# Head logits interleaved with half steps of the K projection in a sparse attention layer

**Profile.** The page is one execution under the profiler, slowest core; times in us unless marked ns, Lnnn a source line. Parts: engine busy times, 40 slices in busy tenths (PEclk is TensorE's granted clock), DMA queues, the critical chain, the costliest instruction groups (busy, mean ns, idle before and its releaser), DMA issues.

```text
span 186.9 us, 2864 instructions; the slowest of 8 cores (185.9 to 186.9 us)
## 1 busy us (share of the span) xinstructions
PE 178.8 (96%) x970; PEld 151.3 (81%) x970; DVE 127.3 (68%) x321; ACT 127.8 (68%) x227; POOL 115.9 (62%) x72
## 2 busy tenths in 40 slices
PE   7799999999989999999999999999999999999980
PEld 7588888898768888888888888999878878889960
DVE  1455832369878988778898978915367888696453
ACT  4377775475587678876687787249638889998460
POOL 2222200070792968899949999539993787899900
PEclk9999999999999999999999999999999999999999
DMA  5999999958992555648657069995546564691003
GB/s 126 261 335 328 341 348 295 363 166 211 305 250 70 162 174 153 166 73 274 184 89 250 1 170 297 328 309 193 159 146 235 196 204 168 232 334 75 0 4 112
DMA packets 13871, 37.79 MB, mean 202 GB/s; under 512 B 1808, under 2 KB 4496, under 8 KB 13856
## 3 DMA queue, kind: packets, MB, share of 16 engines
q1 hardware_dynamic: 13712, 37.34, 64.5%
q10 hardware_dynamic: 144, 0.26, 0.4%
HBM read 34.39 MB, written 0.52 MB: 187 GB/s over the span
## 4 chain that ended last, share of the span: by engine, by line
PE 90%; DMA 3%; ACT 2%; DVE 1%; issue 1%; SPq 0%; DVEq 0%; ACTq 0%
PE banks L642 20%; PE banks L644 20%; PE banks L643 20%; PE banks L775 8%; PE banks L947 4%; PE banks L932 4%; PE banks L921 3%; DMA first_b<-x_first 3%; PE banks L730 1%; PE banks L729 1%; PE banks L719 1%; PE banks L715 1%; PE banks L713 1%; PE banks L796 1%; PE banks L797 1%; ACT banks L1065 1%
## 5 line engine op out<-in xcount | busy, mean ns | idle before, releaser
L553 POOL TENSOR_TENSOR wlo<-wraw,whi 128x1024 fp32r<-128x1024 f32 x18 | 43.0, 2401 | 18.2 <-ACT whi L986 18.2
L642 PE MATMUL banks<-whi,xh 128*128 128x512 f32 x72 | 28.1, 391 | 0.0
L644 PE MATMUL banks<-whi,xl 128*128 128x512 f32 x72 | 28.0, 390 | 0.0
L643 PE MATMUL banks<-wlo,xh 128*128 128x512 f32 x72 | 28.0, 389 | 0.0
L986 ACT ACTIVATE whi<-wraw 128x1024 fp32r<-128x1024 f32 x20 | 20.8, 1052 | 6.5 <-DMA wraw<-units 6.5
L553 POOL TENSOR_TENSOR more_lo<-more_raw,more_hi 128x1024 fp32r<-128x1024 f32 x9 | 21.4, 2394 | 5.2 <-ACT more_hi L986 5.2
L642 PE MATMUL banks<-xh,whi 128*128 128x512 f32 x52 | 20.5, 395 | 0.0
L643 PE MATMUL banks<-xl,whi 128*128 128x512 f32 x52 | 20.3, 390 | 0.0
L644 PE MATMUL banks<-xh,wlo 128*128 128x512 f32 x52 | 20.3, 390 | 0.0
L1107 ACT ACTIVATE junk_low<-key,cand 128x512 bf16<-128x512 f32 (+1 forms) x16 | 13.3, 829 | 6.7 <-DVE cand L1351 4.9
L1107 ACT ACTIVATE junk_high<-key,cand 128x512 bf16<-128x512 int16 (+1 forms) x16 | 12.3, 770 | 5.6 <-DVE cand L1351 4.2
(11 more groups left out here) (237 smaller groups left out, 469.3 us busy)
## 6 DMA issues: line engine op xcount, KB each, us to landing
wraw<-units SPq DMA_DIRECT2D x24, 512.0 KB, 5.1
more_raw<-units SPq DMA_DIRECT2D x9, 512.0 KB, 5.3
rows<-x_rows SPq DMA_DIRECT2D x8, 512.0 KB, 16.2
xraw<-xT SPq DMA_DIRECT2D x6, 512.0 KB, 11.1
whi_raw<-units SPq DMA_DIRECT2D x4, 512.0 KB, 6.7
adm<-admit SPq DMA_DIRECT2D x2, 512.0 KB, 5.1
iqraw<-w_iq_tables SPq DMA_DIRECT2D x1, 532.0 KB, 19.5
iqraw<-w_iq SPq DMA_DIRECT2D x1, 520.0 KB, 17.5
```

The costliest lines, as they stand in the source:

```text
L553: g.tensor_tensor(unit_lo(n), unit_raw(n), unit_hi(n).bitcast(F32), ALU.subtract).then_inc(S["w_lo"], 1)
L642: mm(acc, lh, rh, start=first, stop=False)
L643: mm(acc, lh, rl_, start=False, stop=False)
L644: return mm(acc, ll, rh, start=False, stop=last)
```

**Starting point.**

- median of 3 runs: 189.58 us (189.21 to 189.9)
- profiled execution: 188.74 us, span 186.9 us on the slowest core, 185.9 to 186.9 over the cores
- granted TensorE clock: 0.992 to 0.999 of full speed
- TensorE matmuls: busy 178.8 us, 96%
- VectorE: busy 127.3 us, 68%
- ScalarE: busy 127.8 us, 68%
- GpSimd: busy 115.9 us, 62%
- chain of waits that ended last: TensorE 90%, DMA 3%, ScalarE 2%, VectorE 1%

**Task.**

```python
xn = rms_norm(x, norm_pre_g)                      # x: 1024 x 1024
proj = xn @ w_in
(h, b_gate, c_gate, z_conv, q, k, v, z_attn, q_idx, k_idx, w_idx) = split(proj)
# q, k, v: 8 heads x 64; q_idx: 4 heads x 64; k_idx: one head of 64; rotary on the first quarter
...
logits = jnp.einsum("bqhd,bsd->bqhs", qib, k_idx) * (IDX_DIM ** -0.5)
score = jnp.einsum("bqh,bqhs->bqs", wb * (IDX_HEADS ** -0.5), jax.nn.relu(logits))
score = jnp.where(admissible[None], score, -jnp.inf)
_, sel = lax.top_k(score, 256)
...
att = softmax(where(valid, q . k[sel] * HEAD_DIM ** -0.5, -inf)); o = att @ v[sel]
y = concat([conv_branch, o * silu(z_attn)]) @ w_out
x = x + rms_norm(y, norm_post_g)
```

**Change tried.** Between the logit products stands now one half step of K each, from logits(2) on. The norm's two groups of transposes stand one and a half steps and one step earlier in TensorE's order. ScalarE rounds each late half of K's weights ahead of the copy of the norm that it followed, and unit 4 ahead of all relus; the copy of the row norm follows the relu of logits(1) instead of logits(3). GpSimd forms the head weights `wI` before the remainder of the index key's second half. The DMA queue gets the late halves before it waits for the index key, and unit 4 and the rest of the rotary tables before it waits for the index queries.

```diff
--- before.py
+++ after.py
@@ -476,15 +476,17 @@
                 sp.dma_start(unit_raw(3)[:, THIRD], t_in["third"]).then_inc(unit_loaded[3], 16)
                 for t in range(4, TILES):
                     load_rows(t)
+                for n in (2, 3):
+                    sp.dma_start(unit_raw(n)[:, FOURTH], t_in["fourth"][n - 2]).then_inc(second_loaded[n], 16)
                 sp.wait_ge(S["ki_sum"], 2)
                 sp.dma_start(ks[0:RH, :], kk[RH:ROT, :]).then_inc(S["ki_swapped"], 16)
                 sp.dma_start(ks[RH:ROT, :], kk[0:RH, :]).then_inc(S["ki_swapped"], 16)
-                for n in (2, 3):
-                    sp.dma_start(unit_raw(n)[:, FOURTH], t_in["fourth"][n - 2]).then_inc(second_loaded[n], 16)
+                load_unit(4)
+                for a, table in enumerate((rotC, rotS)):
+                    sp.dma_start(table[ROT:P, :], t_in["rot"][a][ROT:P, :]).then_inc(S["tables_loaded"], 16)
 
                 sp.wait_ge(S["iq_psum"], 1)
                 sp.dma_start(adm[:], t_in["admit"]).then_inc(S["adm_loaded"], 16)
-                load_unit(4)
                 load_unit(5)
                 load_unit(6)
 
@@ -503,8 +505,6 @@
                         of, to = 2 * ROT * b + ROT * r, HD * r
                         sp.dma_start(Kf[to:to + ROT, b, :], rotG[of:of + ROT, :]).then_inc(k_back[b], 16)
 
-                for a, table in enumerate((rotC, rotS)):
-                    sp.dma_start(table[ROT:P, :], t_in["rot"][a][ROT:P, :]).then_inc(S["tables_loaded"], 16)
                 sp.dma_start(xg[:], t_in["own_T"]).then_inc(S["xg_loaded"], 16)
                 sp.dma_start(taps[:], t_in["taps"]).then_inc(S["taps_loaded"], 16)
                 gather_k(0)
@@ -582,9 +582,6 @@
 
             halo = rstd[:, TILES - 2:TILES - 1]
             pool.wait_ge(S["k2_lo"], 2)
-            pool.wait_ge(S["ki_hi"], 2)
-            g.tensor_tensor(kiH[HD:P, HALF:SEQ], kk[0:HD, HALF:SEQ], kiH[0:HD, HALF:SEQ].bitcast(F32), ALU.subtract).then_inc(S["ki_rest"], 1)
-            pool.wait_ge(S["ki_rest"], 1)
             pool.wait_ge(S["iq_ready"], 1)
             pool.wait_ge(S["rstd_ready"], 1)
             g.tensor_scalar(wI[:], w_raw[:], own, own, ALU.mult, ALU.mult).then_inc(S["wI_ready"], 1)
@@ -598,6 +595,11 @@
             for n in (2, 3):
                 pool.wait_ge(*unit_is_hi(n))
                 g.tensor_tensor(unit_lo(n)[:, FOURTH], unit_raw(n)[:, FOURTH], unit_hi(n)[:, FOURTH].bitcast(F32), ALU.subtract).then_inc(S["w_lo"], 1)
+                if n == 2:
+                    pool.wait_ge(*unit_is_split(n))
+                    pool.wait_ge(S["ki_hi"], 2)
+                    g.tensor_tensor(kiH[HD:P, HALF:SEQ], kk[0:HD, HALF:SEQ], kiH[0:HD, HALF:SEQ].bitcast(F32), ALU.subtract).then_inc(S["ki_rest"], 1)
+                    pool.wait_ge(S["ki_rest"], 1)
             for n in (4, 5, 6):
                 split_unit(n)
             pool.wait_ge(S["xg_loaded"], 16)
@@ -804,11 +806,10 @@
                 i = nc.tensor.transpose(pb[2][:, h * P:(h + 1) * P], iq[:, h, :, :].rearrange("p c d -> p (c d)"), ident[:])
             i.then_inc(S["qiT_psum"], 1)
             k_second(4, 2)
+            norm_rows(0)
             k_second(5, 2)
-            k_second(6, 2, (0,))
-            norm_rows(0)
-            k_second(6, 2, (1,))
             norm_rows(1)
+            k_second(6, 2)
             pe.wait_ge(S["ki_lo"], 1)
             pe.wait_ge(S["qi_hi"], 1)
             pe.wait_ge(S["qi_lo"], 2)
@@ -817,22 +818,19 @@
             pe.wait_ge(S["ki_rest"], 1)
             pe.wait_ge(S["k_raw"], 1)
             logits(1)
-            pe.wait_ge(S["k_raw"], 3)
-            logits(2)
-            logits(3)
             pe.wait_ge(S["rbc_ready"], 2)
             pe.wait_ge(S["r_built"], 2)
             mm(pb[7][:, 0:OWN], ones[:], r_diag[:], start=True, stop=True).then_inc(S["r_psum"], 1)
             k_second(0, 3, (0,))
-            logits(4)
-            logits(5)
+            pe.wait_ge(S["k_raw"], 3)
+            logits(2)
             k_second(0, 3, (1,))
-            logits(6)
-            k_second(1, 3, (0,))
-            logits(7)
-            k_second(1, 3, (1,))
-            for k in (2, 3):
-                k_second(k, 3)
+            logits(3)
+            for j in range(4, len(LOGITS)):
+                half_step = j - 2
+                k_second(half_step // 2, 3, (half_step % 2,))
+                logits(j)
+            k_second(3, 3)
             pe.wait_ge(S["r_ready"], 1)
             own_unit(Q_BLOCK, 0, 7)
             for j, ks_ in ((1, (4, 5)), (2, (6, 7))):
@@ -1065,16 +1063,13 @@
                 A(pb[IDX_BANKS[j % 3]], pb[IDX_BANKS[j % 3]], ACT.Relu, scale=IDX_SCALE).then_inc(S["relu_ready"], 1)
 
             for n in range(2):
+                round_fourth(2 + n)
                 act.wait_ge(S["rbc_psum"], n + 1)
                 A(rbc[:, half[n]], pb[7], ACT.Copy).then_inc(S["rbc_ready"], 1)
-                if n:
-                    relu(0)
-                round_fourth(2 + n)
-            for j in range(1, len(LOGITS)):
+            round_unit(4)
+            for j in range(len(LOGITS)):
                 relu(j)
                 if j == 1:
-                    round_unit(4)
-                if j == 3:
                     act.wait_ge(S["r_psum"], 1)
                     A(rb[:], pb[7][:, 0:OWN], ACT.Copy).then_inc(S["r_ready"], 1)
             for n in (5, 6):
```

**Predicted.** TensorE was taken as the bottleneck: it gains about 0.9 us, but a wait at the convolution's second block leaves only 0.19 us, so 189.58 us before becomes 189.4 us, range 188.6 to 190.3.

**Effect.** The edit cost 0.71% of the run time.

| | before | after |
|---|---|---|
| median, 9 runs each | 189.58 us | 190.63 us |
| ratio of the times | | 1.0071, 95% interval 1.0038 to 1.0104 |
| profiled execution, span of the slowest core | 188.74, 186.9 us | 190.20, 188.3 us |
| spans over the cores | 185.9 to 186.9 us | 187.0 to 188.3 us |
| granted TensorE clock | 0.992 to 0.999 | 0.992 to 0.997 |

The kernel became 0.7% slower. The forecast was no change (189.4 us).

What follows compares the result with a forecast made beforehand.

Steps and rivals of the forecast that it cites:

- TensorE gains 0.9 us by the end of the logits: Head logits and norm transposes: a logit hole of 0.77 us and 0.16 us before the second transposes go, about 0.9 us.
- The hole of 0.77 us in the logits: Head logits: the product at 53.77 us was followed only at 54.77, its bank not free, 0.77 us over the usual step.
- the search begins 0.95 us later: Top-k search: more K work ahead of the last logits delays the finished key, so the search begins about 0.95 us later.
- search and TensorE meet next at the second block of the convolution: Convolution's second block: TensorE waits for VectorE's last value remainders; slack 1.14 us less 0.95 leaves 0.19 us of 0.9.
- all behind the search comes 0.95 us later: From search to last value remainders: a serial chain, so all behind it moves by the same 0.95 us.
- the 0.7 us that the prediction's times imply: Convolution's second block: remainders at 123.08 us and TensorE there at 122.35, so TensorE waits.
- the early loads count for nothing: DMA queue: loads issued earlier put 1.4 MB ahead of the admission mask, but the queue was half empty; counted as nothing.
- the named way to the slower side: Swapped halves or mask land a microsecond late, key and search slip 2 us: 190.4 us; chance of slower 0.20.

Runs made afterwards that it cites:

- the first four experiments: Against the kernel before: order without new loads 1.0064; loads alone 1.002; after with unit 7 rounded earlier 1.005; order with old loads and unit 7 earlier 1.0054.
- the last two experiments: Units 7 to 10 and the query projection's copy rounded one search step earlier: in the interleaved order with old loads 0.9973, in the kernel before 1.0041.

**Why the prediction was wrong.**

The forecast was 189.4 us against 189.58 before, no change; measured were 190.63 us, 0.7% slower.

**The main cause.** The interleaved order makes the top-k search begin 0.93 us later (core 7, counted from the last matmul of the index queries: 22.71 instead of 21.78), and ScalarE's program rounds the weights of V between the steps of that search, each of which counts the scores above a candidate. Unit 7, the first block of V's weights, stands behind the third count. Its remainder on GpSimd, which TensorE needs, ended at 70.24 us before, 0.33 us ahead of TensorE's first product of V at 70.57. After, it ended 0.90 us later, counted from the index queries, and TensorE waited for it 1.7 us on every core. 0.90 - 0.33 plus 0.15 us from the end of the remainder to the next matmul is 0.72 us: V starts that much later, the convolution 0.81. The figures close: TensorE was ready for V 1.12 us earlier, unit 7 came 0.90 us later, and the slack of 0.33 us was used up, which makes 1.69 us of waiting against the measured 1.68. The small slack alone, with the search on time, would have let at most 0.33 of the 1.12 us through.

The measured loss of the order without the new loads was 0.64% (interval 0.36 to 0.92), and 0.81 us is 0.43% of 189.58, inside the interval. With units 7 to 10 rounded a count earlier (and the copy of the query projection with them) and the same order, TensorE's waits for them fell from 1.7 to 0.4 us (core 0), the convolution began 0.5 us earlier than before the change instead of 0.8 us later on the two cores that kept the full clock until then, and the ratio was 0.9973 (0.9942 to 1.0005), where the same order without that move had 1.0064 (1.0036 to 1.0092) on another chip. The move is no gain of its own: in the kernel before it cost 0.4% (ratio 1.0041, 1.0008 to 1.0074). That the ties between search and weights turn the gain into a loss is shown by the traces and by these runs; that the order then gains over the original kernel is likely but not clear of noise.

**That TensorE gains 0.9 us by the end of the logits: right, a little small.** The hole of 0.77 us in the logits disappeared. Counted from the index queries, TensorE could have started V at 28.59 (the matmul at 68.87 plus a step of 0.23, minus 40.51) instead of 29.71, so it was 1.1 us early (core 7).

**That the search begins 0.95 us later: right.** It was 0.93 us on the cores whose loads were in time.

**That search and TensorE meet next at the second block of the convolution, with 1.14 us of slack, so that 0.19 us of the gain stays: wrong, and this is the step that failed.** An earlier meeting had only 0.33 us of slack: unit 7's remainder at the start of V. It was not looked for, because the search was treated as a chain that feeds only the attention mask and the late remainders of V. But ScalarE executes one program in order, and whatever stands behind a count in it waits for the count. That the unit's data was already there is shown by the interleaved order with only unit 7 rounded a count earlier: ScalarE rounded it at 65.76 us without waiting for its transfer, where it stood at 67.18 without the move. The Trainium skill, Perfetto Trace Analysis, Tensor Engine Instruction (MATMUL, LD_WEIGHTS), says that ScalarE, VectorE and GpSimd are strict FIFO, that is, each works off its instructions in order; the rounding that moved with its place in ScalarE's program agrees.

**That all behind the search comes 0.95 us later: wrong too.** What ends it, the last remainders of V, began only 0.25 us later on core 7 (80.12 instead of 79.87 after the index queries). The search before contains idle time that a late start uses up, among it 0.46 us in which ScalarE waited for the transfer of unit 11. An estimate from these figures: had nothing else held TensorE back, it would have come 1.12 us earlier to remainders that are 0.25 us later, with 1.14 us of slack, so it would have waited about 0.2 us at the convolution's second block, not the 0.7 us that the prediction's times imply. In no run did it wait there.

**That the early loads count for nothing: not in every execution.** In the profiled execution after, the mask landed 0.7 to 2.45 us late on five cores and on three of them the swapped halves 0.55 to 1.77 us late, the search began up to 2.4 us later than before, and the latest core had the convolution 2.3 us later. Without the new loads no core showed this, and the kernel lost as much (1.0064 against 1.0071). The loads alone in the old kernel gave 1.002 (0.9999 to 1.004), with one core 1.1 us late. Late loads were the named way to the slower side, with 190.4 us; that the measured 190.63 lies close to it is luck, since the order lost as much without them, by the wait for unit 7. The Trainium skill, DMA: Bandwidth & Descriptors, Queues, rings and completion order, says that on each DMA engine a ring's descriptors are consumed in order; a mask that landed 9.0 to 11.5 us after its issue, instead of 4.4 to 6.9 us before, with more transfers ahead of it, fits.

How often the loads are late stays open, but it is not the same everywhere. Of the spans of all cores in the nine executions after, 30 of 72 were over 188.0 us. With the same loads and order, unit 7 rounded a count earlier, measured on the chip of the first four experiments, it was 1 of 48, and there the loads made no difference to the time (ratio 1.005 with them, 1.0054 without); with the interleaved order and the old loads it was 2 of 40. Whether the late loads added anything to the 1.05 us between the two medians is therefore not known.

**What to carry to other kernels.**

Before a stage is stretched to fill holes on the bottleneck, list every task that other engines have placed behind that stage's end in their own programs, not only its data consumers, and compare each one's finish with the time at which the bottleneck asks for it; the least slack, here 0.33 us, decides, and not the last or most obvious meeting. When an engine's helper tasks are placed between the steps of a serial loop, their places have to move when the loop's start moves: a step earlier here when the search starts later, and back when it starts earlier, since too early they wait for their transfers and hold up the loop. And cutting one such tie shows only the next: moving unit 7 alone changed the start of the convolution by less than 0.1 us.

**What the runs showed of the hardware that was not expected.**

After the pause of 1.68 us for a late operand the first matmul takes 0.47 us in the profile instead of 0.39, and the next one starts 0.31 us after it instead of 0.23: each wait costs TensorE nearly 0.1 us beyond its own length. That is how V's start, 0.72 us late, becomes a convolution 0.81 us late. A pause is not needed for it: before, the first K product behind the small products of the row norm took 0.48 us, and the next started 0.32 us after it, without a wait.

On the chip of the last two experiments the granted clock fell late in the program, in the interleaved order with four units moved on core 0 to a mean of 0.81 between 120 and 126 us, and the kernel before took 194.85 us instead of the 188.55 us of the chip of the other four. In the profiled execution of before the granted clock of core 7 in the same window was 1.00. What made that chip differ was not looked into.
